# Residual additions of four normed stages: VectorE instead of GpSimd

## The edit

GpSimd no longer adds `norm_t` to `xres`. VectorE does it in the loop of `post`, one step after it has formed the block, and counts the same semaphores.

```diff
@@ gpsimd, end of each normed stage
                     sum_squares(lambda k: wait_evacuated(pool, out_units[name] + k), acc, KT - 2)
-                    for half, tok in enumerate(HALF):
-                        for k in range(KT):
-                            if half == 0:
-                                pool.wait_ge(t_first, T_FIRST[name] + k + 1)
-                            else:
-                                pool.wait_ge(t_ready, T_FIRST[name] + k + 1)
-                            nc.gpsimd.tensor_tensor(xres[:, k, tok], xres[:, k, tok], norm_t[k % 4][:, tok],
-                                                    ALU.add).then_inc(x_done if half else x_first, 1)
@@ vector, post
                             nc.vector.scalar_tensor_tensor(norm_t[k % 4][:, tok], acc[:, k, tok], gain(g, l, k), SPREAD_POST[half],
                                                            ALU.mult, ALU.mult).then_inc(t_ready if half else t_first, 1)
+                        if 1 <= k <= KT:
+                            dve.wait_ge(t_ready if half else t_first, T_FIRST[name] + k)
+                            nc.vector.tensor_tensor(xres[:, k - 1, tok], xres[:, k - 1, tok], norm_t[(k - 1) % 4][:, tok],
+                                                    ALU.add).then_inc(x_done if half else x_first, 1)
                         if half == 0 and k == 1:
                             half_take(name, how, 1, 0)
```

## What the kernel has to compute

```python
for l in range(DEPTH):
    if l < N_A_LAYERS:
        a = diff_attention(rms_norm(h, a_norm_pre[l]), ...)
        h = h + rms_norm(a, a_norm_post[l])
    else:
        ...
        a = forgetting_attention(rms_norm(h, b_norm_pre[j]), ...)
        h = h + rms_norm(a, b_norm_post[j])
    f = conv_ffn(rms_norm(h, ffn_norm_pre[l]), ...)
    h = h + rms_norm(f, ffn_norm_post[l])
```

## Baseline

| what | value |
|---|---|
| median of 3 runs | 3205.21 us (3203.14 to 3205.51) |
| the profiled execution | 3205.55 us, its span 3203.7 us |
| granted TensorE clock, mean | 0.996 |
| PE busy | 3157.0 us (99%) |
| DVE busy | 1713.2 us (53%) |
| ACT busy | 1156.2 us (36%) |
| POOL busy | 529.2 us (17%) |

### One profiled run, no edit

How to read it: one execution, slowest core, us unless ns; L and a number is a source line. 1 busy time by engine, 2 the same in 40 slices (tenths; PEclk the granted TensorE clock), 3 DMA queues, 4 the chain that set the end, 5 groups by cost and what they waited for, 6 DMA issues and landing times.

```text
span 3203.7 us, 42675 instructions
## 1 busy us (share of the span) xinstructions
PE 3157.0 (99%) x14986; PEld 2545.4 (79%) x14986; DVE 1713.2 (53%) x2735; ACT 1156.2 (36%) x1886; POOL 529.2 (17%) x482
## 2 busy tenths in 40 slices
PE   8999999999999999999999999999999999999999
PEld 6888876788888888776888878678888986788887
DVE  4434577543445444586543444557647546566474
ACT  4324246322223222344322232644324335443242
POOL 0000336200020000255100030231000332310003
PEclk9999999999999999999999999999999999999999
DMA  4355331233333323321333333122323231223332
GB/s 121 96 144 146 97 109 37 86 103 92 93 100 94 109 85 104 83 66 41 93 104 92 97 94 113 45 66 66 107 85 104 77 94 47 60 73 104 89 101 81
DMA packets 528365, 288.04 MB, mean 90 GB/s; under 512 B 13603, under 2 KB 520198, under 8 KB 528256
## 3 DMA queue, kind: packets, MB, share of 16 engines
q1 hardware_dynamic: 523648, 273.32, 29.5%
q0 software_dynamic: 4608, 13.30, 1.5%
HBM read 284.30 MB, written 10.02 MB: 92 GB/s over the span
## 4 chain that ended last, share of the span: by engine, by line
PE 87%; DVE 5%; issue 3%; ACT 3%; POOL 1%; DMA 0%; DVEq 0%; ACTq 0%; POOLq 0%; SPq 0%
PE bank L1945 67%; PE bank L1963 5%; PE bank L2147 3%; PE bank L2257 2%; PE bank L1980 2%; PE bank L2299 2%; PE bank L2322 1%; PE bank L2081 1%; PE bank L2018 1%; PE bank L2040 1%; ACT w_hi L833 1%; DVE w_lo L1322 1%; ACT tap_v L987 0%; DVE prod L1555 0%; DVE scaled_g L1435 0%
## 5 line engine op out<-in xcount | busy, mean ns | idle before, releaser
L833 ACT ACTIVATE w_hi<-w_raw 128x1024 fp32r<-128x1024 f32 (+1 forms) x471 | 527.6, 1120 | 1399.7 <-PE bank L1945 719.6
L1945 PE MATMUL bank<-h_hi,w_hi 128*128 128x512 f32 x2420 | 949.5, 392 | 6.8 <-DVE h_lo L1352 3.8
L1945 PE MATMUL bank<-h_hi,w_lo 128*128 128x512 f32 x2420 | 942.4, 389 | 0.0
L1945 PE MATMUL bank<-h_lo,w_hi 128*128 128x512 f32 x2408 | 937.6, 389 | 0.0
L1322 DVE TENSOR_TENSOR w_lo<-w_raw,w_hi 128x1024 fp32r<-128x1024 f32 (+1 forms) x439 | 607.4, 1384 | 519.3 <-ACT w_hi L833 519.3
L1945 PEld LDWEIGHTS bank<-h_hi,w_hi 128*128 128x128 f32 x2420 | 453.8, 188 | 113.9 <-issue 14.6
L1945 PEld LDWEIGHTS bank<-h_hi,w_lo 128*128 128x128 f32 x2420 | 453.9, 188 | 95.6
L1945 PEld LDWEIGHTS bank<-h_lo,w_hi 128*128 128x128 f32 x2408 | 451.7, 188 | 95.5 <-issue 1.9
L1945 PE MATMUL bank<-act_hi,w_hi 128*128 128x512 f32 x924 | 360.3, 390 | 0.0
L1945 PE MATMUL bank<-act_lo,w_hi 128*128 128x512 f32 x924 | 360.0, 390 | 0.0
L1945 PE MATMUL bank<-act_hi,w_lo 128*128 128x512 f32 x924 | 359.9, 390 | 0.0
(11 more groups left out here) (340 smaller groups left out, 4154.4 us busy)
## 6 DMA issues: line engine op xcount, KB each, us to landing
w_raw<-in_ffn_w_gate_dram SPq DMA_DIRECT2D x88, 512.0 KB, 3.8
w_raw<-in_ffn_w_up_dram SPq DMA_DIRECT2D x88, 512.0 KB, 3.8
w_raw<-in_ffn_w_down_dram SPq DMA_DIRECT2D x64, 704.0 KB, 4.6
w_raw<-in_ffn_w_in_dram SPq DMA_DIRECT2D x88, 512.0 KB, 3.8
w_raw<-in_ffn_w_out_dram SPq DMA_DIRECT2D x32, 704.0 KB, 4.7
w_raw<-in_w_in_dram SPq DMA_DIRECT2D x34, 512.0 KB, 3.8
w_raw<-in_a_w_qkv_dram SPq DMA_DIRECT2D x24, 512.0 KB, 3.8
w_raw<-in_w_out_dram SPq DMA_DIRECT2D x16, 512.0 KB, 3.9
```

What stands on the lines that cost most here:

```text
L833: nc.scalar.activation(split_home(c)[0][:, 0:nk, 0:cols], raw[c % 2][:, 0:nk, 0:cols], ACT.Copy).then_inc(hi_ready, 1)
L1945: mm = nc.tensor.matmul(result(c)[0:cols, :], w[:, k, 0:cols], x[k], start=(k == 0 and n == 0), stop=(k == nk - 1 and n == 2))
```

## Timing with the edit

The edit hardly moved the run time (+0.15%).

The changed kernel takes 3208.96 us (median of 20 runs, 3207.45 to 3210.2), the kernel before 3204.23 us in the same set (20 runs, 3202.13 to 3205.59). The ratio is 1.0015, 95% interval 1.0009 to 1.0021: 4.7 us slower. The profiled execution took 3209.43 us, its span is 3206.5 us.

What follows compares the result with a forecast made beforehand. The prediction took TensorE, busy 99% of the span, to bound the kernel. It summed 3205.2 us + 4.5 us for three boundaries + 0.7 us for the tail to 3210 us, range 3204.5 to 3218 us.

Steps and rivals of the forecast that it cites:

- its largest term: Second half of each of the three boundaries: VectorE's additions ahead of h_lo and a delaying diagonal, +1.0 us each.
- Prices: VectorE's queue: an addition holds it 0.34 us, a norm_t 0.40 us.
- Its way to a clear slowdown: Boundaries: each VectorE operation holds its queue 0.47 us, a step takes 1.42 us, 13 us are lost, time 3219 us.
- A step of 1.13 us on VectorE against 1.16 us on TensorE: Boundaries: VectorE's step grows from 0.79 to about 1.13 us, just keeping pace with TensorE's 1.16 us.
- First halves: Each boundary until the second h_lo: four additions ahead, 1.4 us, less shorter h_lo pieces; net +0.5 us.
- Second halves: Each boundary: three additions, 1.0 us, precede the first h_lo, the next statistics' diagonal delays the last ones; +1.0 us.
- the next statistics' diagonal: Second half of each boundary: it delays the last h_lo pieces; part of the +1.0 us, no size of its own.
- The end after conv_1: Tail: +0.4 us for slower additions; second half's diagonal waits about 1.0 us, gets 0.6 us back; about +0.7 us.
- The step that failed: End after conv_1: GpSimd's 0.69 us a block becomes 0.74 us on VectorE, +0.4 us.
- the quiet GpSimd: First halves: without GpSimd beside them, h_lo pieces of 0.90 and 0.86 us shrink to some 0.40 us.

Runs made afterwards that it cites:

- three additions on GpSimd: Changed kernel, but at the three boundaries GpSimd again adds blocks 0 to 2 of each half; 3207.29 us, ratio 1.0009 to the kernel before.

## Afterwards

### Why the prediction was right

It forecast 3210 us, a little slower. It had the direction and the place of the loss, VectorE's queue at the three boundaries. That the number came out to 0.1 us (4.8 us forecast, 4.7 us measured) is in part luck: its terms add up to 5.2 us, the boundaries lost a little more than it said (4.94 us for 4.5), the end lost nothing (-0.14 to -0.70 us for +0.7), and its largest term had the right size by another sum than it gave.

The main cause of the measured outcome: at the three boundaries TensorE gets the early h_lo blocks later, because VectorE now puts the residual additions ahead of them in its queue. (An h_lo is the low part of a block, which TensorE multiplies; a step is what VectorE does for one block: norm_t, addition, h_lo.) The boundaries grew by 4.94 us (78.29 to 83.23 us). With the same additions on VectorE, but each h_lo formed one step earlier, they lasted 79.93 us and the kernel took 3204.9 us against 3203.6 us for the kernel before in that set; with the additions of the boundaries put back on GpSimd they lasted 78.25 us and the kernel took 3204.0 us.

- Prices. The prediction took 0.34 us of the queue for an addition, from a neighbour of the same shape, and 0.40 us for a norm_t. Measured 0.33 to 0.34 and 0.39 us. Its way to a clear slowdown, that each operation holds its queue for its whole 0.47 us, did not occur.
- A step of 1.13 us on VectorE against 1.16 us on TensorE, so VectorE keeps pace. Right: after the third block of a half TensorE ran at 0.71 + 0.45 us a step.
- First halves, forecast +0.5 us, from four additions ahead of the second h_lo less what two h_lo save when GpSimd is quiet: measured +0.62, +0.29 and +0.63 us. The two h_lo that took 0.90 and 0.86 us beside GpSimd shrank to 0.39 us, as forecast. But the second h_lo of the first boundary ended only 0.28 us later (4.84 us after the first norm_t, 4.56 before); what TensorE last waits for is the third, with five additions ahead of it, which ended 0.61 us later (5.96 us, 5.35 before). At the middle boundary, where TensorE and not VectorE was the chain before, the third ended 0.34 us later.
- Second halves, forecast +1.0 us: measured +1.13, +1.15 and +1.12 us. The size was right, the sum behind it only in part. It counted three additions ahead of the first h_lo, 1.0 us, and named the next statistics' diagonal as a further delay (the diagonal is a small matrix that VectorE forms from the identity and the reciprocal roots, for TensorE to spread over a block). That this came to the measured size is luck. In fact the third h_lo is what TensorE waits for: five additions, 5 x 0.335 = 1.68 us, stand ahead of it, about 0.5 us of that come back (VectorE's queue had stood still for 0.3 us, of which 0.22 us shows between the records, for an h_hi that came behind GpSimd's addition; and its h_lo of 0.49 to 0.57 us became 0.48 us), so it ends 5.30 us after the half's first norm_t where it ended at 4.12 us. The third block begins at 5.36 us instead of 4.43 us, 0.93 us later. The remaining 0.2 us are TensorE's slower start after the wait and one later wait of 0.1 us, which is all that the diagonal and the other additions cost.
- The end after conv_1, forecast +0.7 us, +0.4 us for a diagonal that comes later and +0.4 us for slower additions: wrong. Measured -0.70 us in the changed kernel, and -0.14 us in a kernel with the same end whose last transposes ran at the low clock, as they did before. The diagonal came 0.4 us later, as forecast (9.35 us from the first norm_t of one half to that of the next, 8.94 before). The step that failed is the next one, 0.69 us a block on GpSimd against 0.74 us (norm_t and addition) on VectorE, eight times. It compared rates and left out the handover: GpSimd began 0.56 us after the first norm_t and ended 6.07 us after it, VectorE's last addition ended after 5.90 us, so 0.2 us less and not 0.4 us more. Another 0.4 us lie behind the last copy out of PSUM, in the last store (3.05 us in the kernel with the end alone changed, 3.42 before), which no run explains. In the changed kernel 0.56 us more go with the granted clock: its last ten transposes took 1.50 us at 1.00 where those of the kernel with the end alone changed took 2.49 us at 0.50, and its last store 0.3 us longer. With the low clock in both, boundaries and end together make about 4.8 us (4.94 - 0.14, an estimate from one profile of each kernel).

How the start of the third block sets a second half, at the first boundary, us after that half's first norm_t:

| kernel | third h_lo ends | third block begins | half lasts |
|---|---|---|---|
| before | 4.12 | 4.43 | 13.58 |
| h_lo one step earlier | 4.58 | 4.63 | 14.02 |
| three additions on GpSimd | 4.93 | 4.98 | 14.33 |
| changed | 5.30 | 5.36 | 14.71 |
| GpSimd busy beside | 6.74 | 6.79 | 17.67 |

In the first four the half lasts 9.15 to 9.39 us from the third block on. In the last, where GpSimd adds constants beside the changed kernel, it lasts 10.88 us: VectorE's step is longer than TensorE's (1.47 against 1.16 us), and the clock was down. At the middle boundary of that kernel, where the clock stayed up, it lasts 10.04 us.

The prediction credited the quiet GpSimd with some 0.9 us in a first half (two h_lo from 0.90 and 0.86 us to 0.40 us) and with nothing in a second. With GpSimd adding constants beside the changed kernel, the boundaries took 10.4 us more, 8.0 us of it in the second halves: VectorE had no slack left there.

### What to carry to other kernels

Adding work to an engine that streams pieces to another costs what stands ahead of the first pieces that the other waits for, even if the steady rate still fits (a step of 1.13 us on VectorE against 1.16 us on TensorE here); look at the order in the queue before moving work away again, since forming each h_lo one step earlier gave back 3.3 us of 4.9 us here. Price an operation by the distance of starts in the trace, and a handover between engines by the first start and the last end, not by the rate. An engine taken off a piece of work also stops disturbing its neighbour: count that too, from the pieces that ran beside it.

### What the runs showed of the hardware

VectorE's h_lo, which reads both its tensors from SBUF, took 0.47 to 0.49 us alone in the changed kernel. Beside a GpSimd addition that reads SBUF it took 0.83 us where 0.55 us of that addition were left, and 0.50 us where 0.21 us were left: in all 29 cases it ended 0.28 us after the addition. norm_t, with one of its inputs in PSUM, took 466 to 482 ns in the 43 cases before the change that lie wholly beside a GpSimd addition, and 466 to 485 ns in all 64. The Trainium skill, SBUF — State Buffer, section Who interferes with whom, says that a VectorE instruction with two SBUF inputs contends with a GpSimd instruction that reads SBUF, that the ports they share are an exclusive lock, and that an instruction with at most one SBUF input does not contend (outside modes that use two ports); the traces agree, with these numbers.

With GpSimd adding beside the changed kernel, TensorE's granted clock fell from 1.00 to 0.86 and 0.79 over two stretches of 6 and 4 us (means over a stretch; the two levels are 2.4 and 1.2 GHz) when TensorE waited in pieces of at most 0.9 us for h_lo, and was busy 4.28 us in the 6.00 us of the first of them. But at the middle boundary it was busy 4.20 us of 6.00 us, with the same waits, and the clock stayed at 1.00; these runs don't show what decides. At the first boundary the waits made the third block begin 2.36 us later than before the change, and the half grew by 4.09 us; at the middle one, without the low clock, it grew by 3.29 us.
